# Expert quads: where the next quad's gathering products stand, and over how many banks the last quad combines

**Profile.** The page is one execution under the profiler, slowest core; times in us unless marked ns, Lnnn a source line. Parts: engine busy times, 40 slices in busy tenths (PEclk is TensorE's granted clock), DMA queues, the critical chain, the costliest instruction groups (busy, mean ns, idle before and its releaser), DMA issues.

```text
span 1814.0 us, 30075 instructions
## 1 busy us (share of the span) xinstructions
PE 1630.4 (90%) x12258; PEld 1212.5 (67%) x12258; DVE 826.9 (46%) x1503; ACT 641.5 (35%) x1171; POOL 69.3 (4%) x70
## 2 busy tenths in 40 slices
PE   8999877787879999988788787999999999999997
PEld 8995434343435869544344343599998989999897
DVE  5652121212214754322121212388866656886664
ACT  4421110111112653211111101266557655655763
POOL 0100000000001000000000000100001120000111
PEclk9999999999999999999899999999999999999999
DMA  7878999999999534999999999935542344554233
GB/s 267 309 272 361 428 428 428 428 428 429 428 428 401 194 116 154 384 429 428 429 428 428 428 428 428 409 127 173 168 162 94 96 161 134 169 171 156 93 102 108
DMA packets 62010, 527.50 MB, mean 291 GB/s; under 512 B 7008, under 2 KB 7264, under 8 KB 36832
## 3 DMA queue, kind: packets, MB, share of 16 engines
q1 hardware_dynamic: 61920, 526.22, 72.7%
HBM read 525.15 MB, written 1.05 MB: 290 GB/s over the span
## 4 chain that ended last, share of the span: by engine, by line
PE 55%; DMA 37%; DVE 6%; ACT 1%; issue 1%; SPq 0%; DVEq 0%
DMA ring<-experts 35%; PE banks L555 11%; PE banks L559 10%; PE banks L561 10%; PE banks L560 10%; PE banks L760 7%; PE banks L737 2%; DMA ring<-dense 2%; PE banks L778 2%; DVE arena L1673 1%; DVE ring_parts L1653 1%; PE banks L616 1%; DVE hT L1798 1%; DVE arena L1679 1%; PE banks L621 0%
## 5 line engine op out<-in xcount | busy, mean ns | idle before, releaser
L559 PE MATMUL banks<-arena_parts,ring_parts 128*128 128x256 f32 (+1 forms) x1444 | 416.4, 288 | 9.3 <-ACT arena L1209 5.0
L561 PE MATMUL banks<-arena_parts,ring_parts 128*128 128x256 f32 (+1 forms) x1444 | 408.7, 283 | 0.0
L560 PE MATMUL banks<-arena_parts,ring_parts 128*128 128x256 f32 (+1 forms) x1444 | 408.3, 283 | 0.0
L555 PE MATMUL banks<-arena 128*128 128x128 f32 (+5 forms) x2448 | 348.5, 297 | 1.9 <-ACT arena L1209 1.3
L555 PEld LDWEIGHTS banks<-arena 128*128 128x128 f32 (+2 forms) x2448 | 310.6, 197 | 58.1 <-issue 44.2
L760 PE MATMUL banks<-ring,arena 128*32 128x512 f32 x1536 | 207.9, 669 | 116.7 <-DMA ring<-experts 116.7
L1653 DVE TENSOR_TENSOR ring_parts<-ring,ring_parts 128x1024 fp32r<-128x1024 f32 x204 | 245.2, 1235 | 100.6 <-ACT ring_parts L1209 87.7
L559 PEld LDWEIGHTS banks<-arena_parts,ring_parts 128*128 128x128 f32 x1444 | 272.3, 189 | 20.0 <-issue 7.5
L1209 ACT ACTIVATE ring_parts<-ring 128x1024 fp32r<-128x1024 f32 x208 | 215.7, 1055 | 179.6 <-DMA ring<-dense 177.6
L560 PEld LDWEIGHTS banks<-arena_parts,ring_parts 128*128 128x128 f32 x1444 | 272.6, 189 | 0.2
L561 PEld LDWEIGHTS banks<-arena_parts,ring_parts 128*128 128x128 f32 x1444 | 272.2, 189 | 0.0
(11 more groups left out here) (216 smaller groups left out, 1507.4 us busy)
## 6 DMA issues: line engine op xcount, KB each, us to landing
ring<-experts SPq DMA_DIRECT2D x96, 2048.0 KB, 24.4
arena<-experts SPq DMA_DIRECT2D x79, 2048.0 KB, 24.3
ring<-dense SPq DMA_DIRECT2D x224, 512.0 KB, 4.8
consts_x<-experts SPq DMA_DIRECT2D x16, 2048.0 KB, 25.3
arena<-experts SPq DMA_DIRECT2D x2, 1024.0 KB, 8.4
consts_x<-consts_in SPq DMA_DIRECT2D x2, 1024.0 KB, 16.6
vecs<-vecs_in SPq DMA_DIRECT2D x1, 1125.5 KB, 12.7
hT<-h_in SPq DMA_DIRECT2D x2, 544.0 KB, 4.5
```

Source lines behind the costliest of these rows:

```text
L555: return pe.matmul(o, lhsT, rhs, start=(k == 0), stop=(k == n - 1))
L559: pe.matmul(o, lhsT[0], rhs[0], start=(k == 0), stop=False)
L560: pe.matmul(o, lhsT[0], rhs[1], start=False, stop=False)
L561: return pe.matmul(o, lhsT[1], rhs[0], start=False, stop=(k == n - 1))
```

**Old kernel.**

- median of 3 runs: 1816.24 us (1814.93 to 1816.32)
- profiled execution: time, span: 1815.77 us, 1814.0 us
- mean granted TensorE clock: 0.976
- PE busy: 1630.4 us (90%)
- DVE, ACT busy: 826.9 us (46%), 641.5 us (35%)
- HBM read: 525.15 MB, 290 GB/s over the span
- chain that ended last: PE, DMA: 55%, 37% (ring<-experts 35%)

**Reference program.**

```python
def expert_block(args):
    xb, e = args
    hh = jax.nn.silu(xb @ w_gate[e]) * (xb @ w_up[e])
    return hh @ w_down[e]
ys = lax.map(expert_block, (xs, blk_expert)).reshape(p_slots, d)
y = jnp.zeros((n + 1, d), ys.dtype).at[slot_tok].add(ys * slot_w[:, None])[:n]
```

**Modification.** In every quad but the last, `prep` is called ahead of row 2 (behind the first pair of rows) instead of ahead of row 4 (behind the second), with the wait for ScalarE's second copy ahead of it. In the last quad, which has no `prep`, the combination of the quad before uses four banks (6, 7, 0, 1) instead of two, and four of its chunks stand ahead of the wait for the hidden values instead of two; VectorE's additions read the same banks.

```diff
                     for k in range(8):
                         if k % 4 == 0:
                             pe.wait_ge(s["xs_ready"], i * 2 + (k // 4 + 1))
-                        if k == 4 and not last:
+                        if k == 2 and not last:
+                            pe.wait_ge(s["xs_ready"], i * 2 + 2)
                             prep(i + 2)
                         w = weights(k)
 ...
-                    combine(i, chunks=range(2))
+                    banks = (6, 7, 0, 1) if last else (6, 7)
+                    combine(i, banks, range(len(banks)))
                     pe.wait_ge(s["h_ready"], i + 1)
 ...
-                    combine(i, chunks=range(2, DC))
+                    combine(i, banks, range(len(banks), DC))
 ...
                     for c in range(DC):
-                        add(i, c)
+                        add(i, c, (6, 7, 0, 1) if last else (6, 7))
```

**Effect.** Change in run time: +0.32%.

The changed kernel takes 1820.73 us (median of 9 runs, 1819.68 to 1823.39) beside 1815.34 us of the kernel before (9 runs, 1812.91 to 1816.89). The ratio is 1.0032, with a 95% interval of 1.0023 to 1.0041: 0.32% slower, or 5.8 us of 1815 (4.2 to 7.4). The prediction had said 1814.9 us and no change that counts.

What follows compares the result with a forecast made beforehand. The weights' transfers at 428 GB/s were taken to bind the long middle of both expert stages. Start and end together +0.6 us, tail -2 us, sum -1.4 us: 1814.9 us, between 1811 and 1818.5.

Steps and rivals of the forecast that it cites:

- The cost at the start: First quad of each expert stage: second slot given back 5.85 us later, queue dry about 2.8 us, in each of two layers.
- the saving at the end: Quad 14: the gathering fills TensorE's wait for the second pair, saving 3 us in layer 0 and about 2 in layer 1.
- four banks in the last quad: Between the last quad's gate and down products: four chunks ahead take out about 1 us, -2 us for two layers.
- the slower side: Quad 14's gathering wholly at half clock: about 3 us more per layer, 1821 us; chance of a slower result 0.12.

**Why the prediction was wrong.**

**The main cause: the weights' transfer queue runs dry in the first quad of each expert stage.** A quad is one pass over four experts' weights, which come in six pairs of rows; quad 14 is the last but one of the sixteen. When the first quad begins, all weight buffers are full and hardly any transfer runs (4 GB/s from 140 to 142 us). The first pair's buffer is given back after 1.8 us, and its refill of 2,048 KB keeps the queue busy for 4.9 us (an estimate from the 428 GB/s of the stage). Before the change the second buffer followed at once; with the gathering (5.85 us) between the pairs it follows too late, and from 149 to 151 us the rate is 33 GB/s instead of 410. Everything behind it in the layer is bound by transfers at 428 GB/s, so the first weights of quad 14 come about 2.6 us later, in each of two layers. With the gathering moved in the first quad alone the kernel took 1818.04 us beside 1815.13 (ratio 1.0022); with it moved in all the others but not there, 1813.44 beside 1815.21 (0.9995); with it ahead of the first pair in that quad, 1828.26 (1.0074).

**The cost at the start was forecast, and rightly sized.** The prediction said that the second buffer's late release leaves the queue dry for about 2.8 us per layer; 2.6 us were measured (401.5 to 401.9 us from the stage's first gathering to quad 14 with the gathering moved in the first quad, 398.7 to 399.7 without, apart from one profiled layer at 400.8).

**The step that failed is the saving at the end.** The prediction set 3 us in layer 0 and 2 us in layer 1 against that cost, since the gathering of quad 14 would fill the wait for the second pair, and 1 us more per layer from four banks in the last quad. Together this was to give back 7 us, more than the 5.6 that the start was to cost. Measured, the tail from quad 14's first products to the next norm's sums took 47.8 and 48.0 us, beside 48.2 and 46.7 before: nothing came back. Three things stood in the way.

1. *The clock of quad 14.* The prediction took quad 14 as it stood in the old trace and left out that the quads ahead of it change as well. When every quad gathers behind its first pair, TensorE gets done earlier and then waits for the next quad's first weights in one piece, 4.78 us, where it had waited 3.22 and 2.40 us in two. It comes out of that at a granted clock of 0.50, and the first pair takes 3.64 us and the gathering 6.68. With the gathering moved in quad 14 alone the wait was 1.54 us, the two took 1.92 and 5.92 us, and the tails were 46.1 and 45.8 us, about 2 us shorter than in the full change. Part of this was luck, as behind quads in the old order that wait was 3.2 us in five of the ten stage ends profiled. That TensorE runs at either 1.2 or 2.4 GHz and falls to the lower level when it has been idle is what "TensorE: Matmul & The Clock Gate" of the Trainium skill states in the section "Part 1: The HAM clock gate"; the trace agrees, with a granted clock of 0.50 behind the wait and 3.64 us against 1.92 for the same 16 instructions.

2. *The tail is bound by transfers almost as closely as by TensorE.* Even at full clock, with the gathering moved in quad 14 alone, 2.1 and 0.9 us of the forecast 3 and 2 came (tails of 46.1 and 45.8 us beside 48.2 and 46.7 before). Behind quad 14's saving the last quad waits 0.8 us for its weights. The norm that follows waits 1.06 and 0.71 us for ScalarE, which first splits four blocks of the next stage's dense weights, and these stand in the queue behind the experts' weights: in the kernel after, the chain of waits has 15.32 us from such a block's issue to its landing in layer 0. Without these two waits 3.9 and 2.4 us would have come (an estimate: 2.1 + 0.78 + 1.06 and 0.9 + 0.79 + 0.71). ScalarE's splits in layer 1, first of the kernel before and then of the kernel after:

```profile
1171.91 3.89 ACT L1209 ACTIVATE ring_parts<-ring 128x1024 fp32r<-128x1024 f32 x4
```

```profile
1177.79 1.06 ACT L1211 ACTIVATE ring_parts<-ring 128x1024 fp32r<-128x1024 f32 x1 [1.01 <-DMA ring<-dense]
...
1180.46 1.06 ACT L1211 ACTIVATE ring_parts<-ring 128x1024 fp32r<-128x1024 f32 x1 [0.19 <-DMA ring<-dense]
```

Before, the four blocks had landed and ran back to back; after, each waits for its transfer, and TensorE waits for ScalarE:

```profile
1174.48 1.93 PE L780 MATMUL banks<-arena 128*32 128x512 f32 x16 [0.52 <-DMA arena<-experts]
...
1181.97 2.40 PE L555 MATMUL banks<-consts_x,arena 128*128 128x256 f32 x10 [1.70 <-ACT consts_x L1198]
```

This too is no matter of the first quad: with the gathering moved in all the others but not there, the last quad waited 0.56 and 0.23 us for its weights and the norm 0.87 and 1.18 us for ScalarE.

3. *The four banks.* They do shorten the last quad, by 0.8 us of the forecast 1 (5.55 us from the first chunk to the down products instead of 6.35). In the full change this ends in the 0.52 us wait for weights and the wait for ScalarE above. With the four banks alone the kernel took 1815.5 us beside 1815.13, ratio 1.0003 (0.9992 to 1.0013).

**The sum.** 2 x 2.6 us lost at the start, nothing back at the end, makes 5.2 us; measured are 5.8 (4.2 to 7.4). The prediction named as a way to the slower side that the gathering of quad 14 runs wholly at half clock, with 1821 us. That this meets the measured 1820.73 us is luck: the gathering ran at half clock only in part (6.68 us, where twice 5.85 would be 11.7). By itself the half clock cancels a gain and makes no loss: with it in place and the first quad unchanged the kernel was no slower than before.

**Missed, but without cost.** The prediction did not see that the earlier gathering meets VectorE's mask of slots, which is ready only some 2.6 us after the quad before ends. TensorE waits 0.9 us for it in the quads at the stage's beginning. With the gathering moved in all quads but the first, these waits were there (4.6 us in six, over both layers), and quad 14 still began 399.2 us behind the stage's first gathering.

**Left open.** In layer 1 of the kernel after, the queue also thins out once more, behind the late release of quad 14's second pair: 180 GB/s from 1146 to 1148 us, beside 422 before. The kernel with every quad but the first moved has the same release order in quad 14, thins out too (213 GB/s from 1144 to 1146 us) and shows no loss; what the thinning costs stays open. With the gathering moved in quad 14 alone, where it ran at full clock, the rate stayed at 410 GB/s or more from 1134 to 1156 us. Open is also how the gathering in its old place in the first quad, moved in quad 14 and with four banks together would do.

**What to carry to other kernels.**

In a stage bound by transfers, the work that matters most is what stands ahead of a buffer's release while the queue is short: here in the first quad, where all buffers are full, and a delay there is never made up, while in the fourteen quads behind it the same order costs nothing in the end. Before moving work between two releases, draw the queue from the moment the first refill goes out and ask whether the next one is issued before it ends. And a saving read from a wait in one iteration must be read again with all the iterations ahead of it changed too: several short waits joined into one can bring TensorE's clock down just where it is needed, as the wait of 4.78 us did here.

**What the runs showed of the hardware.**

- How idle time is cut can decide what it costs. In layer 1 of the kernel before, quad 14 waits 1.61 and 2.97 us, each time ahead of a block of 16 products, and both blocks take 1.92 us. With the gathering moved in all quads but the first, it waits 4.23 us in one piece in layer 1, and the block behind takes 3.64 us. Two waits are no safe way either: behind 3.22 and 2.40 us the blocks took 2.48 and 3.47 us (layer 0 before), behind 3.23 and 2.98 us 1.92 and 3.62 us (layer 0, only the banks changed). Behind one wait of 4.2 to 5.0 us the block took 3.64 us in all six stage ends profiled.

```profile
1130.12 1.92 PE L760 MATMUL banks<-ring,arena 128*32 128x512 f32 x16 [1.61 <-DMA ring<-experts]
1135.01 1.92 PE L760 MATMUL banks<-ring,arena 128*32 128x512 f32 x16 [2.97 <-DMA ring<-experts]
```

```profile
1131.35 3.64 PE L762 MATMUL banks<-ring,arena 128*32 128x512 f32 x16 [4.23 <-DMA ring<-experts]
```

- In this case the transfer-bound stretch hides the half clock: 428 GB/s over 312 us at a mean clock of 0.95 and of 0.91, with TensorE busy 251.9 and 257.1 us.
